# Issuing the later weight chunks from two engines in turn instead of one

## The diff under test

Chunks 19 to 161 were all issued by SyncE in one loop. After the change SyncE issues those with an even number and ScalarE those with an odd number, on a queue of its own. ScalarE's issues stand in its program ahead of its work for a stage: before it waits for the end of stage g it issues all odd chunks whose slot comes free within that stage, each behind a wait for `c_done`.

```diff
@@ SyncE
             for q in range(RING, NQ):
-                chunk(q)
+                if q % 2 == 0:
+                    chunk(q)
@@ ScalarE
+            odd = [q for q in range(RING, NQ) if q % 2]
+
+            def chunks_until(q_end):
+
+                while odd and odd[0] <= q_end:
+                    q = odd.pop(0)
+                    act.wait_ge(sg("c_done"), q - RING + 1)
+                    act.dma_start(c_raw[q % RING][:, :], chunks[q][3]).then_inc(sg(landed(q)[0]), 16)
+
+            chunks_until(last_of[("out", 0)] + RING)
             squares(0)
             root(0)
             act.wait_ge(sg("h_rstd"), past("h_rstd") + 1)
             for g in range(FF // D):
+                chunks_until(last_of[("ff1", g)] + RING)
...
                 for j in range(2):
                     act.wait_ge(sg("hidden_turned"), past("hidden_turned") + 2 * g + j + 1)
                     A(hid[:, g, j, :, :], m8(bank[4 + j][:, :]), ACT.Square).then_inc(sg("hidden_squared"), 1)
+            chunks_until(NQ)
             squares(1)
             root(1)
```

## The program it belongs to

```python
def reference(x, p, ...):            # one layer, x: (1, 512, 2048) float32
    u = rmsnorm(h, norm_mix)
    z = u @ w_in                     # RWKV-7 heads and forgetting attention on z
    ...
    h = h + jnp.concatenate([y_rw, y_fox], axis=-1) @ w_out     # 2048 x 2048
    u = rmsnorm(h, norm_mlp)
    h = h + jnp.square(jax.nn.relu(u @ w_ff1)) @ w_ff2          # 2048 x 8192, 8192 x 2048
    gate = jax.nn.sigmoid(rmsnorm(h, norm_ple) @ w_ple_gate)    # 2048 x 2048
    h = h + gate * (p @ w_ple_proj)                             # 256 x 2048
    return rmsnorm(h, norm_final)
```

## Where the time went without the edit

| | us |
|---|---|
| median of 3 runs | 1254.4 |
| lowest and highest | 1251.19, 1255.28 |
| the profiled execution | 1262.66 |
| its span on the slowest core (core 1) | 1260.5 |
| spans of the 8 cores | 1250.3 to 1260.5 |
| TensorE busy on core 1 | 1045.8 |

### One profiled run, no edit

How to read it: one execution, slowest core, us unless ns; L and a number is a source line. 1 busy time by engine, 2 the same in 40 slices (tenths; PEclk the granted TensorE clock), 3 DMA queues, 4 the chain that set the end, 5 groups by cost and what they waited for, 6 DMA issues and landing times.

```text
span 1260.5 us, 23345 instructions; the slowest of 8 cores (1250.3 to 1260.5 us)
## 1 busy us (share of the span) xinstructions
PE 1045.8 (83%) x10398; PEld 623.4 (49%) x10398; DVE 483.6 (38%) x831; ACT 300.9 (24%) x458; POOL 197.2 (16%) x97
## 2 busy tenths in 40 slices
PE   3689999999999999999999999967666666665664
PEld 2468767776777767777777664322111111111121
DVE  5986767465464664655746533100000000000001
ACT  4644542332423323334233221000000000000001
POOL 2513322222222222222222220000000000000000
PEclk9899999999999999999999998998999999999998
DMA  8883211211112221111211549999999999999993
GB/s 252 296 255 113 84 52 51 61 52 59 53 52 89 82 69 52 51 53 51 69 52 34 173 130 328 328 327 338 342 340 326 337 335 335 336 339 336 337 339 130
DMA packets 41347, 234.44 MB, mean 186 GB/s; under 512 B 6384, under 2 KB 6640, under 8 KB 18336
## 3 DMA queue, kind: packets, MB, share of 16 engines
q1 hardware_dynamic: 41248, 232.95, 56.0%
HBM read 232.41 MB, written 0.52 MB: 185 GB/s over the span
## 4 chain that ended last, share of the span: by engine, by line
PE 53%; DMA 36%; DVE 7%; issue 2%; ACT 2%; DVEq 0%; SPq 0%; ACTq 0%
DMA c_raw<-w_ff 30%; PE bank L511 12%; PE bank L774 12%; PE bank L776 9%; PE bank L775 9%; DMA c_raw<-w_gate 5%; PE bank L868 3%; DVE f_lo L1115 2%; PE bank L500 1%; PE bank L501 1%; DVE rn L1212 1%; DVE x_all L1124 1%; DMA x_near<-xT 1%; PE bank L559 1%; PE bank L553 1%
## 5 line engine op out<-in xcount | busy, mean ns | idle before, releaser
L774 PE MATMUL bank<-x_all,w_hi 128*128 128x512 f32 x544 | 243.1, 447 | 0.0
L1461 POOL TENSOR_TENSOR w_lo<-w_raw,w_hi 128x1024 fp32r<-128x1024 f32 x68 | 163.9, 2411 | 501.4 <-ACT w_hi L907 499.7
L868 PE MATMUL bank<-c_raw,act_op 128*64 128x512 f32 x640 | 156.3, 613 | 76.5 <-DMA c_raw<-w_ff 61.3
L776 PE MATMUL bank<-x_all,w_lo 128*128 128x512 f32 x544 | 214.5, 394 | 0.0
L775 PE MATMUL bank<-x_all,w_hi 128*128 128x512 f32 x544 | 213.7, 393 | 0.0
L868 PE MATMUL bank<-c_raw,hid 128*64 128x512 f32 x512 | 125.4, 608 | 77.3 <-DMA c_raw<-w_ff 77.3
L1399 DVE TENSOR_TENSOR h<-bank,h 128x512 f32<-128x512 f32 x4 | 2.8, 691 | 404.3 <-PE bank L868 404.1
L868 PEld LDWEIGHTS bank<-c_raw,act_op 128*64 128x64 f32 x640 | 43.1, 138 | 184.6 <-issue 91.5
L774 PEld LDWEIGHTS bank<-x_all,w_hi 128*128 128x128 f32 x544 | 102.1, 188 | 45.4 <-issue 19.5
L868 PEld LDWEIGHTS bank<-c_raw,hid 128*64 128x64 f32 x512 | 36.9, 137 | 165.1 <-issue 165.1
L776 PEld LDWEIGHTS bank<-x_all,w_lo 128*128 128x128 f32 x544 | 102.3, 188 | 23.7
(11 more groups left out here) (262 smaller groups left out, 1306.0 us busy)
## 6 DMA issues: line engine op xcount, KB each, us to landing
c_raw<-w_ff SPq DMA_DIRECT2D x128, 1024.0 KB, 34.0
w_raw<-w_tiles SPq DMA_DIRECT2D x68, 512.0 KB, 3.9
c_raw<-w_out SPq DMA_DIRECT2D x16, 1024.0 KB, 10.8
c_raw<-w_gate SPq DMA_DIRECT2D x16, 1024.0 KB, 33.9
f_raw<-w_first SPq DMA_DIRECT2D x12, 1104.0 KB, 12.1
f_last<-w_first SPq DMA_DIRECT2D x4, 1104.0 KB, 11.5
x_raw<-xT SPq DMA_DIRECT2D x8, 512.0 KB, 17.0
c_raw<-w_ple SPq DMA_DIRECT2D x2, 1024.0 KB, 24.1
```

What stands on the lines that cost most here:

```text
L774: mm(acc[g % 2][:, :], wh, x_all[:, kt, 0, :], start=kt == 0, stop=False)
L776: last = mm(acc[g % 2][:, :], wl, x_all[:, kt, 0, :], start=False, stop=kt == KT - 1)
L868: last = mm(bank[pair + j][ph, :], a, c_raw[q % RING][:, f], start=q in starts, stop=q in ends, skip_group_check=True)
L1461: G.tensor_tensor(w_lo[:, n % 2, :, :], w_raw[:, n % 3, :, :], w_hi[:, n % 2, :, :].bitcast(F32), ALU.subtract).then_inc(sg("w_split"), 1)
```

## A guess before measuring

The prediction took the kernel from about 740 to 1240 us to be bound by weight reads at the DMA engines' rate. It added 1.5 us at the end to 1254.4 us, giving 1256 us, range 1243 to 1268 us.

## Measured

Change in run time: +0.93%.

| | before | after |
|---|---|---|
| median of 16 runs each, side by side, us | 1254.81 | 1268.53 |
| lowest, us | 1250.57 | 1258.11 |
| ratio after / before | | 1.0093, 95% interval 1.0056 to 1.0130 |
| the same comparison a second time (first experiment) | 1254.66 | 1261.9, ratio 1.0064, 1.0042 to 1.0086 |
| profiled execution, us | 1262.66 | 1273.11 |

The second row has 30 runs before and 8 after. In some runs the cores of one die show a lower granted clock and the time is longer; the medians are over all runs, the ratios leave such runs out.

The account below looks back on a forecast made before the run.

Parts of the forecast that it names:

- within 0.3%: Whole kernel: time stays within 0.3% of the kernel before, chance 0.44; the forecast of 1256 us lies here.
- slower by more than 0.3%: Whole kernel: time rises by over 0.3%, chance 0.32.
- The stretch is bound by the transfers, at 3.13 us a chunk; no byte goes away, and the rate decides.: About 740 to 1240 us: weight reads at 335 GB/s set the end; 143 chunks from the twentieth on cost 448 us.
- More transfers in flight might lift the rate by 2%: Chunk transfers: nineteen in flight instead of eleven, 335 to 342 GB/s, about 1245 us; faster by over 0.3% had chance 0.24.
- interleaving might cost 2%: Chunk transfers: two interleaved streams could cost 2% of 335 GB/s, 9 us of 448, giving about 1265 us.
- ScalarE's own work holds some odd chunks back, against the backlog, at no loss: Each stage's end: ScalarE's evictions send one or two odd chunks perhaps 6 us late, against 34 us to landing; no loss.
- The neighbours q and q+1 land together: Chunk landings: together instead of 3.13 us apart, hidden until the very end, where TensorE has two chunks left: 1 to 2 us.
- the term of 1.5 us: Very end: the amount added to 1254.4 us for TensorE doing two chunks instead of one after the last landing.
- The sum: Whole kernel: 1254.4 + 1.5 = 1256 us.

Follow-up runs that it names:

- first experiment: The changed kernel run once more with no edit, beside the kernel before on the same chip: 1261.9 us, ratio 1.0064 (1.0042 to 1.0086).

## Review

### Why the prediction was wrong about the likeliest case

The prediction gave 1256 us, 1.5 us above before, with "within 0.3%" as the likeliest case (0.44) and slower by more than 0.3% at 0.32. Measured were 0.93% in the first comparison and 0.64% in the second: 12 and 8 us. The range of 1243 to 1268 us holds the second and just the first (1254.8 us times 1.0093 is 1266.5 us). That it does is luck: its upper part was there for a loss of transfer rate by interleaving, which did not come.

**The main cause of the loss** is a lead that the odd chunks get at the split and hand to TensorE at the end. When ScalarE issued its first chunk, its queue was empty and SyncE's held a backlog; odd chunks landed 27 us after issue and even ones 58 us (core 1). As both queues then moved the same bytes (33.98 MB each from 900 to 1100 us), the lead never shrank. When the odd queue ran dry, the last even chunks came at the full rate, each with a waiting odd neighbour, and TensorE had 64 to 80 matmuls, eight to ten chunks, in one piece of 14 us or more. It ended 6.3 us after the last landing (mean of eight cores), where one chunk had ended 2.1 us after it before: 4 to 5 us that nothing covers. Moving the last 24 chunks back to one queue brought the ratio from 1.0064 to 1.0020; starting ScalarE only when the backlog had landed brought it to 1.0023, with 57.1 and 54.5 us to landing. Each alone returned two thirds of the loss, about 5 us of 8.

Step by step:

- *The stretch is bound by the transfers, at 3.13 us a chunk; no byte goes away, and the rate decides.* Right for the stretch; its end is another matter. The DMA engines stayed full and moved 339 to 340 GB/s from 860 to 1220 us on core 1 with two queues and with one on ScalarE. (72 issues went to ScalarE and not 71, which changes nothing.)
- *More transfers in flight might lift the rate by 2%* (the way given for a faster kernel), *or interleaving might cost 2%.* Neither came. With equal queues transfers took 54 to 57 us to land instead of 34, about eighteen chunks in flight instead of eleven, at the rate of 339 to 340 GB/s that one queue reached too. "DMA: Bandwidth & Descriptors" of the Trainium skill, section "Issuing engines are not separate DMA queues", says that DMAs from ScalarE and SyncE run on the same 16 engines and interleave, and that issuing from several saves only issue time. The even split of 33.98 MB and 33.98 MB and the 340 GB/s of either form agree.
- *ScalarE's own work holds some odd chunks back, against the backlog, at no loss.* No loss is right: with every chunk issued by ScalarE the kernel took 1.0001 of the time before. The holding back went the other way too: there the issues held back ScalarE's evictions, and TensorE stood 17.7 to 19.3 us at the start of a stage, again at no loss.
- *The neighbours q and q+1 land together, so TensorE has two chunks instead of one behind the last landing, 1 to 2 us.* This step failed. They did not land together: the second queue was taken to start level with the first, though the prediction itself had 34 us from issue to landing on it, eleven chunks of backlog at the moment when the new queue was empty. Eight to ten chunks stood at the end in place of two, and the term of 1.5 us was 4 to 5 us. Where the start was made level, three to five chunks stood there.
- *The sum.* The pile explains 4 to 5 of the 8 us. With lead and pile both removed the ratio was still 1.0017 (1.0006 to 1.0029), 2 us that the prediction had no term for, and that no run here explains. The rest of the 12 us of the first comparison is within its interval; in its profiled execution two cores also came to the changed stretch 10 to 19 us after the others, that is, late already where the first changed instruction stands.
- *TensorE's clock* was not in the prediction. From the trace before to the one after, the granted clock fell in the chunk stretch (850 to 1240 us, core 1) from 0.98 to 0.91 and TensorE's busy time rose by 22 us, of which 40 matmuls more are some 10. It is not what the 5 us hang on: with the last 24 chunks on one queue the clock was 0.85 in the mean of the eight cores from 860 to 1220 us, against 0.86 in the changed kernel, and the kernel was 0.44% faster. For the 2 us that are left it is not ruled out: in the forms with two queues a matmul took 0.26 to 0.27 us of TensorE's busy time on core 1, in those with one 0.23 to 0.24 us.

### What to carry to other kernels

The second queue shared the busy DMA engines evenly with the first (33.98 MB each in 200 us) and did not widen them (340 GB/s with either number); what it changed is the order of landing. If it starts while the first holds a backlog, its transfers get ahead by about that backlog (31 us here, of 34) and stay ahead, and a consumer that takes both in order is released late and in a burst. Waiting at the split until the old backlog has landed, or going back to one queue before the end, takes most of the loss away; but no form with two queues took as little as the kernel before with one (ratios 1.0017 to 1.0023). Before such a change, read the median from issue to landing: it was close to the lead that the new queue got. And ask of a pile where it stands: pieces of 16 chunks in the middle cost nothing, one of eight to ten at the end cost 4 to 5 us.

### What was not expected of the hardware

- One queue had about eleven chunks (34 us) outstanding in a ring of nineteen; with two level queues it was about eighteen (54 to 57 us), and neither more nor fewer moved the rate: from 860 to 1220 us core 1 moved 336 GB/s in two of the traces and 339 to 340 GB/s in the other five, with one queue and with two in each group. On one queue the issue itself took SyncE 2.8 us in the median (900 to 960 us, core 1, before), on two 0.33 us.
- The kernel with all later chunks on ScalarE's queue had a granted clock of 0.91 from 860 to 1220 us on core 1, where the one with all on SyncE's had 1.00, in the same time. The clock was 0.51 to 0.53 in three stretches of 18 to 21 us in which TensorE mostly stood and waited for ScalarE, and 1.00 in the 29 us pieces of work behind the first two.
- The last transfers of one queue trail: in the trace of before the rate on core 1 fell from 311 to 156 GB/s by 1239 us, and the last chunks still released their matmuls at 1241.7, 1244.2 and 1246.7 us.
